# A two-layer hybrid block in fp32: bank-freeing evictions, head norms and high parts change places

**Profiler page.** How to read it: one execution, slowest core, us unless ns; L and a number is a source line. 1 busy time by engine, 2 the same in 40 slices (tenths; PEclk the granted TensorE clock), 3 DMA queues, 4 the chain that set the end, 5 groups by cost and what they waited for, 6 DMA issues and landing times.

```text
span 981.9 us, 13086 instructions
## 1 busy us (share of the span) xinstructions
PE 949.2 (97%) x4792; PEld 769.8 (78%) x4792; DVE 419.4 (43%) x998; ACT 405.4 (41%) x892; POOL 472.8 (48%) x448
## 2 busy tenths in 40 slices
PE   5999999999999999999999999999999989999998
PEld 5878788887888878777777877789888866777777
DVE  3300138144114433765655433325657664465531
ACT  5332342334224343455455422236544454555531
POOL 3443445534546744664344343344557738534342
PEclk9999999999999999999999999999999989999999
DMA  6433221322333332222212142323334311100013
GB/s 204 121 88 86 67 63 44 94 79 86 107 98 95 86 86 81 71 65 65 57 52 65 66 172 66 105 85 90 101 83 122 107 61 47 44 14 9 23 43 107
DMA packets 41168, 78.71 MB, mean 80 GB/s; under 512 B 3297, under 2 KB 5089, under 8 KB 41105
## 3 DMA queue, kind: packets, MB, share of 16 engines
q1 hardware_dynamic: 40240, 76.30, 25.9%
q10 hardware_dynamic: 864, 1.57, 0.5%
HBM read 75.74 MB, written 2.12 MB: 79 GB/s over the span
## 4 chain that ended last, share of the span: by engine, by line
PE 86%; DVE 6%; ACT 3%; POOL 3%; issue 2%; DMA 1%; SPq 1%; ACTq 0%; DVEq 0%; POOLq 0%
PE Z L1583 23%; PE Z L1585 22%; PE Z L1584 22%; PE A L1808 4%; PE A L1816 2%; PE A L1710 2%; PE A L1723 2%; PE A L1593 1%; PE A L1583 1%; PE A L1776 1%; PE A L1585 1%; PE A L1584 1%; DMA raw<-in_w_in 1%; POOL w_lo L815 1%; PE A L1736 1%
## 5 line engine op out<-in xcount | busy, mean ns | idle before, releaser
L815 POOL TENSOR_TENSOR w_lo<-raw,w_hi 128x512 fp32r<-128x512 f32 (+1 forms) x262 | 341.8, 1313 | 414.9 <-ACT w_hi L522 414.6
L1583 PE MATMUL Z<-w_hi,hT_hi 128*128 128x512 f32 (+1 forms) x832 | 338.1, 406 | 4.7 <-DVE tmp L1126 1.6
L1585 PE MATMUL Z<-w_hi,hT_lo 128*128 128x512 f32 (+1 forms) x832 | 324.0, 389 | 0.0
L1584 PE MATMUL Z<-w_lo,hT_hi 128*128 128x512 f32 (+1 forms) x832 | 323.5, 389 | 0.0
L522 ACT CAST w_hi<-raw 128x512 fp32r<-128x512 f32 (+1 forms) x262 | 157.5, 615 | 266.1 <-PE Z L1585 244.3
L1583 PEld LDWEIGHTS Z<-w_hi,hT_hi 128*128 128x128 f32 x832 | 156.4, 188 | 47.1 <-issue 9.0
L1585 PEld LDWEIGHTS Z<-w_hi,hT_lo 128*128 128x128 f32 x832 | 156.2, 188 | 32.6
L1584 PEld LDWEIGHTS Z<-w_lo,hT_hi 128*128 128x128 f32 x832 | 156.8, 188 | 26.6
L1583 PE MATMUL Z<-w_hi,oT_hi 128*128 128x512 f32 x128 | 51.3, 401 | 1.6 <-DVE tmp L1126 1.1
L639 ACT ACTIVATE x_sb<-x_sb,nmax 128x128 f32<-128x128 f32 (+3 forms) x64 | 35.5, 557 | 38.3 <-DVE nmax L1270 38.3
L1585 PE MATMUL Z<-w_hi,oT_lo 128*128 128x512 f32 x128 | 50.0, 391 | 0.0
(11 more groups left out here) (220 smaller groups left out, 1379.2 us busy)
## 6 DMA issues: line engine op xcount, KB each, us to landing
raw<-in_w_in SPq DMA_DIRECT2D x92, 512.0 KB, 3.8
raw<-in_w_out SPq DMA_DIRECT2D x16, 512.0 KB, 3.7
raw<-in_ret_w_o SPq DMA_DIRECT2D x8, 512.0 KB, 3.3
raw<-in_diff_w_o SPq DMA_DIRECT2D x8, 512.0 KB, 3.4
x_sb<-in_x SPq DMA_DIRECT2D x8, 256.0 KB, 6.1
x_sb<-in_x SPq DMA_DIRECT2D x4, 512.0 KB, 4.6
out<-x_sb SPq DMA_DIRECT2D x8, 256.0 KB, 3.3
raw<-in_w_in SPq DMA_DIRECT2D x4, 416.0 KB, 3.3
```

The costliest lines, as they stand in the source:

```text
L815: pool.tensor_tensor(w_lo[:, s % SPLIT_SLOTS, 0:width], raw[:, c % RAW_SLOTS, s - CHUNK_START[c], 0:width], w_hi[:, s % SPLIT_SLOTS, 0:wid ...
L1583: pe.matmul(out, l_hi, r_hi, start=first, stop=False)
L1584: pe.matmul(out, l_hi, r_lo, start=False, stop=False)
L1585: return pe.matmul(out, l_lo, r_hi, start=False, stop=last)
```

**Timings so far.**

| what | value |
|---|---|
| median of 3 runs | 983.94 us (982.16 to 984.73) |
| profiled execution, its time / its span | 983.71 us / 981.9 us |
| TensorE matmul busy | 949.2 us (97%) |
| VectorE busy | 419.4 us (43%) |
| ScalarE busy | 405.4 us (41%) |
| GpSimd busy | 472.8 us (48%) |
| share of the chain that ended last: TensorE / VectorE / ScalarE / GpSimd | 86% / 6% / 3% / 3% |
| DMA | 78.71 MB, mean 80 GB/s |

**Task.**

```python
# layer 1
z = rms_norm(x) @ w_in                       # 9216 columns: q, k, v, gates, mixing gates
y_r = (norm(retention(q_r, k_r, v_r)) * silu(gate_r)) @ ret_w_o
qd, kd = rms_norm(q_d per head), rms_norm(k_d per head)
y_d = (norm(diff_attention(qd, kd, v_d)) * silu(gate_d)) @ diff_w_o
m = sigmoid(mg_r) * y_r + sigmoid(mg_d) * y_d
x = x + m @ w_out
# layer 2
q_a, k_a, v_a, z_a, c_q, c_kv, k_rope, z_b = split(rmsnorm(x) @ w_in_2)
o_a = dilated_window_attention(rmsnorm(q_a), rmsnorm(k_a), v_a, rel_bias)
o_b = latent_attention(c_q, c_kv, k_rope, positions, ...)
x = x + concat(o_a * silu(z_a), o_b * silu(z_b)) @ w_out_2
```

**Modification.** Four orders change; no arithmetic does.

1. Differential output: for each of groups 20 and 21 VectorE first does all four products out of Z, into four buffers instead of two, and then the four sums. Before, each sum stood behind its product.
2. Layer 2's first gate group (32): VectorE first does all four evictions of Z, then the low parts of the first query and key, interleaved with the gates. Before, these low parts came ahead of the evictions, and each gate one tile behind its eviction.
3. Head norms inside the differential attention: the eight parts run in slots 9 to 16 of groups 15 and 16, before in slots 12 to 19.
4. Second layer's attention on ScalarE: in a step that has both, the high parts of the turned query or key come ahead of the exponential.

```diff
@@ ScalarE, attention()
                         act.copy(pT[:, m % 4, 0:wm], bank2["t", m][:, 0:wm]).then_inc(p_by_act, 1)
+                    if n and turned_at(n - 1):
+                        att_qk(*turned_at(n - 1))
                     if n < N:
                         p0 = prob_at(ph, 0, n, P * (i + 1))
                         act.wait_ge(s_max, set_count(ph, n) + 1)
...
                             act.dma_start(bias[:, h % 2, :], dilated_bias(h + 2)).then_inc(dil_in[h % 2], 16)
-                    if n and turned_at(n - 1):
-                        att_qk(*turned_at(n - 1))
                     if n >= 14 and n % 8 == 6:
                         split_pair((n - 14) // 8)
@@ VectorE, take()
                 elif kind == "mixadd":
-                    dve.scalar_tensor_tensor(tmp[:, t % 2, :], tanh_of(g)[:, t, arg:arg + 512], 1.0, zt,
+                    if g > G_DIFF_OUT and t == 0:
+                        dve.wait_ge(gated, 4)
+                    dve.scalar_tensor_tensor(pT[:, t, :], tanh_of(g)[:, t, arg:arg + 512], 1.0, zt,
                                              ALU.add, ALU.mult).then_inc(z_by_dve, 1)
-                    dve.wait_ge(z_by_dve, dve_evacs[g] + t + 1)
-                    m = m_sb[:, t, arg:arg + 512]
-                    dve.tensor_tensor(m, m, tmp[:, t % 2, :], ALU.add).then_inc(gated, 1)
+                    if t < TT - 1:
+                        return
+                    dve.wait_ge(z_by_dve, dve_evacs[g] + TT)
+                    for tt in range(TT):
+                        m = m_sb[:, tt, arg:arg + 512]
+                        dve.tensor_tensor(m, m, pT[:, tt, :], ALU.add).then_inc(gated, 1)
@@ VectorE, diff_slot()
-                    if normed_in(g) and k in (3, 4):
+                    if normed_in(g) and 9 <= TT * k + t < 17:
                         next(norms[g])
@@ VectorE, the loop over groups
-                if g == G_ATT2 - 1:
-                    att_qk(0, 0)
-                    att_qk(0, 1)
                 if GROUPS[g][4] == "gateT":
-                    for _ in take_gates(g, 1):
-                        pass
+                    for i, _ in enumerate(take_gates(g, TT)):
+                        if i in (TT - 1, TT):
+                            att_qk(0, i - TT + 1)
                 else:
```

**Forecast.** The prediction took TensorE, busy for 97% of the span, as the bound; 2.4 + 1.0 + 2.0 + 0.6 + 0.7 = 6.7 us saved gave 977.2 us, 8 times in 10 between 973.5 and 981.0.

**Outcome.** The kernel now needs 0.73% less time.

The changed kernel takes 975.35 us (median of 4 runs, 975.26 to 976.27); the kernel before took 983.05 us (981.73 to 984.73) beside it. The ratio is 0.9927 with a 95% interval of 0.991 to 0.9944, that is 7.2 us less (5.5 to 8.9).

The account below looks back on a forecast made before the run.

Parts of the forecast that it names:

- the differential output: Differential output: waits of 2.7 us for the product freeing a Z bank; four products in a row counted as 2.4 us saved.
- the head norms: Differential attention: the 1.5 us wait for the normed keys should mostly go, counted as 1.0 us saved.
- layer 2: Layer 2: 3.3 us saved in all, from terms of 2.0, 0.6 and 0.7 us for waits and clock.
- the upper bound: Differential output: the 2.7 us of waits for the product, of which the forecast counted 2.4 us as saved.
- the price of VectorE's postponed attention work: Differential attention: one attention step's work comes later on VectorE, so 1.0 us counted of the 1.5 us wait.
- its slow case of about 987 us: Delayed layer-2 work lengthens the wait and low clock, postponed steps add differential-attention waits; slower by over 0.3%: chance 0.04.
- the gates' banks and the first query's low part together: Layer 2: the 1.6 us gate-bank wait vanishes and the 3.0 us low-part wait shortens, 2.0 us saved for both.
- the second query's low part: Layer 2: TensorE's 1.1 us wait for the second query's low part shortens, 0.6 us saved.
- the clock: Layer 2: 0.7 us counted for less halved clock behind the 3.0 us wait; whether a shorter wait avoids it left open.
- the 2 us or more that the forecast expected TensorE to idle: Layer 2, wait for the first query's low part: TensorE expected still to idle 2 us or more after the change.
- The halved clock: Layer 2: granted clock 0.50 behind the 3.0 us wait for about 5 us, costing some 2.5 us.

**Why the prediction was right, and where its terms were not.**

The forecast was 977.2 us with a range of 973.5 to 981.0; measured were 975.35 us. The direction and the total hold, but one term had the wrong sign and the others were too small. Forecast were 2.4 us for the differential output, 1.0 us for the head norms and 3.3 us for layer 2; the stages of the two profiles gave 3.8, -1.4 and 4.7 us. That errors of 1.4, -2.4 and 1.4 us nearly cancel is luck.

**The main cause.** VectorE and ScalarE now empty the PSUM bank, or make the operand, for which TensorE stood waiting, ahead of work that nothing waited for. Two places gave the time: the differential output (3.8 us) and the start of the second layer's attention (4.7 us); the head norms took 1.4 us back. 3.8 + 4.7 - 1.4 = 7.1 us, against 7.2 us by the ratio of the times. The profiled spans differ by 8.4 us, as the first transposes also started 1.5 us earlier (8.20 against 9.70 us); in the other kernels they started between 8.14 and 9.66 us, so this is not put down to the change. The four parts one by one gave 4.5, 3.0, 2.4 and -0.9 us by their times, 9.0 us together, each good to about 1.2 us; by the lengths of their stages they gave 3.8, 3.2, 1.2 and -1.4 us, 6.8 us together. Among runs with the same mean granted clock, 0.998, they gave 3.8, 2.4, 1.7 and -1.1 us, again 6.8 us together, and the changed kernel's one run at that clock was 6.9 us faster than the kernel before.

**Differential output: mechanism right, term mis-sized, 2.4 us forecast, 3.8 us measured.** The forecast took the 2.7 us of the waits' rows as the upper bound. With this part alone the stretch between the same two matmuls fell from 34.71 to 30.93 us. The rows count idle time from the modelled end of a matmul (0.39 us behind its start), while TensorE starts one every 0.23 us: at one stall 1.09 us in the row were 1.25 us of lost pace, and the next matmul lost another 0.1. With four buffers but the old order the stretch took 34.65 us and the waits stayed at 2.7 us, so the order did it and not the buffers.

**Head norms: wrong sign, 1.4 us lost where a gain of 1.0 us was forecast.** The step that failed was the price of VectorE's postponed attention work. The forecast saw that this work would come later and took 0.5 us off the 1.5 us wait for the normed keys; the keys did give 1.2 us by the starts of the matmuls, but the postponed work cost 2.6 us. It held the copy that empties the bank for the next query's transposes. With the norms alone moved, those transposes waited 1.38 us for the copy, in a group where TensorE had not waited at all, and the stage grew from 151.23 to 152.65 us; with the norms put back into the changed kernel it took 151.25 us. The forecast had named such waits in differential attention, but only as a part of its slow case of about 987 us.

**Layer 2: mechanisms right, 3.3 us forecast for all its terms (2.0, 0.6 and 0.7), 4.7 us measured.** TensorE's lead over the same matmuls of the kernel before tells the terms apart. For the gates' banks and the first query's low part together 2.0 us were forecast and 2.8 measured: 2.2 us at the gates' banks, less 1.1 us in a new wait for scaled probabilities (0.9 us in its row), and 1.8 us at the low part. For the second query's low part 0.6 us were forecast and 0.7 measured, for the clock 0.7 and 1.2. With the evictions alone moved first, the two stalls at the banks were gone and the wait for the first query's low part ended 2.1 us earlier; that VectorE and ScalarE came to the first scores sooner is the likely reason. With the high parts alone ahead of the exponential, the two waits for low parts fell from 3.0 and 1.1 us to 2.0 and 0.4 us. Both parts together bring the first of these waits to 1.2 us, less than the 2 us or more that the forecast expected TensorE to idle.

**The halved clock: a term whose link to the wait was assumed.** The forecast read the 0.50 of the granted clock (the lower of the two levels, 1.2 against 2.4 GHz) as following from the 3.0 us wait, for about 5 us and at a price of 2.5 us. In that profile it lasted 6.8 us. In three kernels whose layer 2 is untouched the same wait of 3.0 us was there and the clock behind it stayed up. With four buffers and the old order, the windows behind the wait:

```profile
797.00:800.00 3.00, 0.41 (x3) 0.44 (x4) 2.02 (x5) 1.34 (x4) 0.05 (x1) 1.00 0.27 78
800.00:802.00 2.00, 2.00 (x15) 1.84 (x14) 2.00 (x7) 1.91 (x6) 1.10 (x1) 1.00 0.00 0
802.00:804.00 2.00, 1.65 (x9) 0.82 (x7) 1.86 (x6) 0.48 (x1) 1.22 (x3) 1.00 0.20 56
```

With the head norms alone moved, where the same wait ended at 802.02 us:

```profile
802.00:804.00 2.00, 1.98 (x14) 1.87 (x15) 2.00 (x9) 1.76 (x6) 0.67 (x1) 1.00 0.01 4
```

There, and with the differential output alone changed, a stretch of 3.4 us at 0.50 came ahead of the wait, behind the stalls for the gates' banks (1.36 and 0.24 us). With four buffers and the old order no such stretch came, and layer 2 took 191.95 us, 1.8 us less than the 193.71 us of the kernel before with its 6.8 us at half clock. So the price was 1.8 us there and not half of 6.8: a part of that stretch fell into the wait itself, and at the full clock TensorE stood 0.7 us for a key's low part soon behind the wait.

One profile of each kernel cannot tell what the change did to the clock, but every run has its mean granted clock. In the 41 runs of the kernel before that were taken beside the experiments it goes from 0.995 (11 runs, 984.38 to 985.56 us) to 1.000 (4 runs, 980.86 to 981.73 us), with a mean of 0.9973; 0.0027 x 982 us are some 2.6 us of TensorE's time at full speed. The changed kernel's four runs have 0.998, 1.000, 1.000 and 1.000, a loss of 0.5 us. At 1.000 its three runs took 975.65 us in the mean and the four of the kernel before 981.20, 5.5 us more; at 0.998 its one run was 6.9 us faster. So by these few runs some 5.5 to 6.9 of the 7.2 us came without the clock and the rest with it. Whether the change itself keeps the clock up stays open: with the norms put back and layer 2 as in the changed kernel, three of four runs had 0.998.

**What to carry to other kernels.**

Where TensorE is the bound, put everything that only frees a PSUM bank ahead of whatever merely uses its result, and judge what a stall costs by the start-to-start pace of the matmuls, not by the idle time in the wait rows. Before moving an operation earlier on an engine whose buffers others wait for, look at what it pushes back there: here a copy that empties a bank was worth more than a norm that is needed later. A drop of the clock behind a wait in one profile does not show that the wait brought it: look at a second kernel with the same wait, and compare runs with the same mean granted clock.

**What the runs showed of the hardware that was not expected.**

VectorE's sum of two SBUF operands (128x512) takes 0.69 us alone, but 1.02 to 1.42 us when GpSimd is making low parts of weights at the same time; the product that reads PSUM keeps its 0.68 us. GpSimd in the first stall of the kernel before:

```profile
586.24 2.96 POOL L815 TENSOR_TENSOR w_lo<-raw,w_hi 128x512 fp32r<-128x512 f32 x2 [4.06 <-ACT w_hi L522]
```

The slow sum runs from 586.66 us, inside this stretch; two low parts take 2.96 us together there, where a single one at 580.89 us took 1.29. The sums at 584.01 and 585.33 us, while GpSimd was idle, took 0.69 us each. The Trainium skill, "SBUF — State Buffer", section "SBUF: two separate sides", says that VectorE with two SBUF inputs and a GpSimd operation that reads SBUF take a shared pair of ports by an exclusive lock. The traces agree in that the sum is stretched beside GpSimd and the product is not; no run here took GpSimd's work away to show it. It made the old order dearer than the 0.69 us of a sum: it was this sum that stood in front of the bank's release.

TensorE's clock at the start of the second layer's attention was halved for 6.8, 3.4 or 0 us in the profiles of four kernels with the same layer 2, and the mean granted clock of one and the same kernel, the kernel before, went from 0.995 to 1.000 over 41 runs. The Trainium skill, "TensorE: Matmul & The Clock Gate", section "What's actually happening", says that the number of matmuls at the lower clock differs between runs of one kernel, there at its start. The four profiles show such a difference in mid-kernel, near stalls of 0.24 to 3.0 us; that it is there in the runs of one kernel too is likely from their mean clocks, but only one of those runs was profiled.
